# A MoE decoder layer on one core: eleven weight slots in the first expert round, and a last pair of its own

## The diff under test

- **Slots.** The first round has DEPTH = 11 slots (`FIRST_SLOT_OF`): six in `ring`, five in `arena`, which grows from 12 rows to 14. Further rounds keep eight. Rows are renumbered (`ROWS`), and small tiles (probs, pT, causal, bias_parts, selT, bias_rows, the router's tables) are folded into one tile `small` and rows 3 and 6.
- **Order of loads.** Expert chunk 0 is issued ahead of mixing chunk 10, chunk 1 ahead of 13 (behind a wait for the scans, `h_ready`), 2 and 3 behind mixing chunk 19, 4 when 15 is used, 5 when 17 is, 6 and 7 when 18 is, and 8 on when 19 is. From chunk 11 on each waits for chunk n - 11.
- **Finer chunks.** In the first two chunks, and in the last pair's chunks 6 to 11, one chunk holds one k of both experts (w2: one m), so PE waits for one chunk at a time; `w1_used` also counts at k = 0 of the first pair.
- **Straight code.** In the first round SP's loads and PE's pairs are written out (16 pairs) and not looped; ACT and DVE loop over 15 and have the last pair apart.
- **Last pair.** No gather and no biases for a next pair. x is put on the banks H by four float32 matmuls with the identity, two after m = 0 and two after m = 1 (`x_on_banks`), and the last scatter adds to it. The first half of Y goes by yH and yL, the second in float32 as `y_whole`. In w2 the half is now the outer loop and kk the inner.
- **End.** ACT sums squares of three quarters from PSUM, DVE of one; the round count is read before the pairs; the final scaling is done by ACT (first halves) and DVE (second halves), POOL has none; ACT issues two output transfers. `fnb` is loaded by SP behind the last weights.
- **Two small loads.** `n2b` (512 KB) and `rw` (128 KB) are issued by ACT after the loop over the merged products instead of before it.

```diff
+DEPTH = 11
+FIRST_SLOT_OF = [(10, 6, 5, 8, 7, 2, 0, 3, 1, 4, 9)[n % DEPTH] for n in range(EP * PAIR_CHUNKS)]
+FINE_FROM = W1_CHUNKS - 2
+FINE_TO = 2
...
-        arena = sb("arena", [P, 12, ROW])
+        arena = sb("arena", [P, 14, ROW])
...
             for first, col in enumerate(columns_of):
+                if first == CH_Y + 2:
+                    next_expert_load(1)
+                if first == CH_AP - 1:
+                    sp_.wait_ge(h_ready, DC)
+                    next_expert_load(2)
                 mix_chunk(first, w_in[0][:, col:col + NB])
...
+            wait_mix_chunk_used(sp_, CH_AP - 1)
+            next_expert_load(4)
+            wait_mix_chunk_used(sp_, CH_AP + 1)
+            load_biases(sp_, slice(0, 2))
+            next_expert_load(5)
+            wait_mix_chunk_used(sp_, CH_RP + 1)
+            next_expert_load(6)
+            wait_mix_chunk_used(sp_, CH_O)
+            next_expert_load(8)
+            wait_mix_chunk_used(sp_, CH_O + 1)
+            next_expert_load(EP * PAIR_CHUNKS)
+            load_final_scale(0)
...
+            def first_load(n):
+                i, j = divmod(n, PAIR_CHUNKS)
+                if n >= DEPTH:
+                    wait_used(*divmod(n - DEPTH, PAIR_CHUNKS))
+                if (i == 0 and j < FINE_TO) or (i == EP - 1 and j >= FINE_FROM):
+                    load_fine(FIRST_SLOT_OF[n], j, i)
+                else:
+                    load(FIRST_SLOT_OF[n], j, i)
...
+            def x_on_banks(t):
+                for half in range(2):
+                    mm(H[2 * t + half][:, :], ident[:], xs[:, t, half * NB:(half + 1) * NB], start=True, stop=False)
+
+            def last_scatter(r):
+                pe.wait_ge(yL_out, (r + 1) * 2 * EP + 1)
+                for t in range(TT):
+                    mm(H[2 * t][:, :], selT[:, t, :], yH[:, 0:NB], start=False, stop=False)
+                    mm(H[2 * t][:, :], selT[:, t, :], yL[:, 0:NB], start=False, stop=True).then_inc(x_full, 1)
+                pe.wait_ge(yL_out, (r + 1) * 2 * EP + 2)
+                for t in range(TT):
+                    mm(H[2 * t + 1][:, :], selT[:, t, :].bitcast(fp32), y_whole[:, :],
+                       start=False, stop=True).then_inc(x_full, 1)
...
+                if isinstance(r, int):
+                    for i in range(EP - 1):
+                        pair(i, i % 2)
...
+                pair(EP - 1, 1, last_pair=True)
+                last_scatter(r)
...
             wait_mix_chunk_used(act, CH_AP + 1)
-            act.dma_start(rw, router_w[0].rearrange("(k p) e -> p k e", p=P)).then_inc(rw_in, 16)
             act.dma_start(rb, router_b[0].partition_broadcast(P)).then_inc(rb_in, 16)
-            act.dma_start(n2b, norm2_scale[0].partition_broadcast(P)).then_inc(norms_in, 16)
...
+            wait_mix_chunk_used(act, CH_RP + 1)
+            act.dma_start(n2b, norm2_scale[0].partition_broadcast(P)).then_inc(norms_in, 16)
+            act.dma_start(rw, router_w[0].rearrange("(k p) e -> p k e", p=P)).then_inc(rw_in, 16)
...
+                for q, (t, half) in enumerate(((0, 0), (0, 1), (1, 1))):
+                    act.wait_ge(x_full, r * 2 * TT + (1, 3, 4)[q])
+                    fn(unread[:, t, half * NB:(half + 1) * NB], H[2 * t + half][:, :],
+                       ACT.Square, accum_out=sumsq[:, t, half:half + 1]).then_inc(squares_summed, 1)
...
+            v.tensor_tensor(stat[:, 0:TT], sumsq[:, :, 0], sumsq[:, :, 1], ALU.add).then_inc(sum_ready, 1)
+            v.tensor_tensor(scaled_x[:, 1, 0:NB], scaled_x[:, 1, 0:NB], fnb[:, 0:NB], ALU.mult)
```

More of the change, by code:

```diff
@@ L377, in _, with load @@
                                   G0 + G_STEPS.index(s) * 2 * P)
[L378 to L392, removed]
+            def load(s, j, i):
+                dst = slot(s)
                 if j < W1_CHUNKS:
@@ L468, in load_round @@
                 load_rest(r, EP // 2 - 1, 0)
[L469 to L479 removed]
+                load_first(r, EP // 2 - 1, 0, of_last=True)
@@ new lines, in load_round, with next_expert_load @@
+                load_rest(r, EP // 2 - 1, 1, last=True)
+                load_final_scale(r)
+            def next_expert_load(until):
+                for n in range(loaded[0], until):
+                    if n % PAIR_CHUNKS == SLOTS and n // PAIR_CHUNKS < EP - 1:
+                        sp_.wait_ge(bias_ready, n // PAIR_CHUNKS + 1)
+                        load_biases(sp_, bass.ds(n // PAIR_CHUNKS * 2 + 2, 2))
+                    first_load(n)
+                loaded[0] = until
+            loaded = [0]
@@ new lines, in _ @@
+            for first, w in ((CH_AP, w_attn_proj), (CH_RP, w_rec_proj), (CH_O, w_out)):
+                for j in range(2):
+                    mix_chunk(first + j, w[0][:, j * NB:(j + 1) * NB])
+            wait_mix_chunk_used(sp_, CH_AP - 1)
+            next_expert_load(4)
+            wait_mix_chunk_used(sp_, CH_AP + 1)
+            load_biases(sp_, slice(0, 2))
+            next_expert_load(5)
+            wait_mix_chunk_used(sp_, CH_RP + 1)
+            next_expert_load(6)
+            wait_mix_chunk_used(sp_, CH_O)
@@ L1160, in expert_round @@
                     act.wait_ge(slot_gated, g + 1)
-                    for half in range(2):
+                    if last_pair:
+                        fn(warm[:], eps[:], ACT.Sqrt)
+                    for half in range(1 if last_pair else 2):
                         act.wait_ge(y_full, g * 2 + (half + 1))
@@ L1558, in expert_round @@
                                                ALU.mult, ALU.subtract).then_inc(yL_out, 1)
-                add_back((u0 + 1 + EP * G0_PAIR, u1 + 1 + EP * G1_PAIR), last=True)
-            expert_round(0)
-            further_rounds(dve, expert_round)
-            mean_square(0)
-            mean_square(1)
+                    if last_pair:
+                        dve.wait_ge(y_full, g * 2 + 2)
+                        v.tensor_scalar(y_whole, Y[1][:, :], slot_gate[:, 0:1],
+                                        None, ALU.mult).then_inc(yL_out, 1)
@@ new lines, in expert_round @@
+                with dve.Fori(0, EP - 1) as i:
+                    pair(i)
+                pair(EP - 1, last_pair=True)
+                dve.wait_ge(x_full, r * 2 * TT + 2)
+                v.tensor_copy(scaled_x[:, 1, 0:NB], H[2][:, :]).then_inc(x_squared, 1)
+                dve.wait_ge(x_squared, r * 2 + 1)
+                v.tensor_tensor_reduce(out=unread[:, 1, half(0)], in0=scaled_x[:, 1, 0:NB],
+                                       in1=scaled_x[:, 1, 0:NB], scale=1.0, scalar=0.0, op0=ALU.mult,
+                                       op1=ALU.add, accum_out=sumsq[:, 1, 0:1]).then_inc(x_squared, 1)
```

390 lines of the change are left out of this document (229 added, 161 removed).

## What the kernel has to compute

```python
xn = rmsnorm(x, norm1_scale)
x = x + hybrid_mixer(xn, ...)      # attention with forget gates, RG-LRU, gates, w_out
xn = rmsnorm(x, norm2_scale)
logits = xn @ router_w + router_b  # 32 experts, the top 4 of each token
for each expert e, tokens tok, gates g:
    h = xn[tok] @ w1[e] + b1[e]                  # w1[e]: 1024 x 2048, 8 MB
    y = clamped_swiglu(h) @ w2[e] + b2[e]        # w2[e]: 1024 x 1024, 4 MB
    acc[tok] += y * g
return rmsnorm(x + acc, final_norm_scale)
```

## Baseline

| | us |
|---|---|
| median of 3 runs | 1244.42 (1240.85 to 1248.24) |
| the profiled execution's own time | 1239.55 |
| its span in the profile | 1237.8 |

### Profiler output for the unedited kernel

The page is one execution under the profiler, slowest core; times in us unless marked ns, Lnnn a source line. Parts: engine busy times, 40 slices in busy tenths (PEclk is TensorE's granted clock), DMA queues, the critical chain, the costliest instruction groups (busy, mean ns, idle before and its releaser), DMA issues.

```text
span 1237.8 us, 15347 instructions
## 1 busy us (share of the span) xinstructions
PE 1134.1 (92%) x6050; PEld 610.7 (49%) x6050; DVE 401.9 (32%) x700; ACT 268.0 (22%) x445; POOL 75.6 (6%) x69
## 2 busy tenths in 40 slices
PE   6999999999999998988898989989998989898985
PEld 5998999976434343433434343434343434343442
DVE  6996866664221222121212111111112212122123
ACT  6567665332101020101011010101010202020101
POOL 1000015100000000000000000000000000000000
PEclk9999999998999999999999999999999999999998
DMA  8535325587999999999999999999999999999992
GB/s 258 205 137 204 126 87 194 178 346 297 427 427 426 428 429 428 428 428 427 429 428 426 429 427 429 425 430 426 427 427 426 429 428 427 426 429 425 430 425 94
DMA packets 55608, 449.40 MB, mean 363 GB/s; under 512 B 8180, under 2 KB 10316, under 8 KB 31000
## 3 DMA queue, kind: packets, MB, share of 16 engines
q1 hardware_dynamic: 54104, 447.76, 87.2%
q10 hardware_dynamic: 1472, 1.20, 0.3%
HBM read 447.89 MB, written 1.05 MB: 363 GB/s over the span
## 4 chain that ended last, share of the span: by engine, by line
PE 60%; DMA 34%; DVE 3%; ACT 2%; issue 1%; SPq 1%; DVEq 0%; ACTq 0%
PE bank L893 18%; DMA arena<-in_moe_w 17%; DMA ring<-in_moe_w 16%; PE bank L845 14%; PE bank L803 6%; PE bank L578 5%; PE bank L580 5%; PE bank L579 5%; PE bank L772 2%; PE bank L875 1%; ACT arena L1138 1%; DMA ring<-in_w_out 1%; DVE low_w L1226 1%; ACT high_w L965 1%; PE bank L645 1%
## 5 line engine op out<-in xcount | busy, mean ns | idle before, releaser
L845 PE MATMUL bank<-ring,arena 128*64 128x512 f32 x1536 | 470.0, 610 | 72.7 <-DMA ring<-in_moe_w 38.0
L845 PEld LDWEIGHTS bank<-ring,arena 128*64 128x64 f32 x1536 | 149.7, 140 | 356.8 <-issue 356.8
L845 PE MATMUL bank<-arena 128*64 128x512 f32 x512 | 235.9, 613 | 0.0
L893 PE MATMUL bank<-ring,arena 128*64 128x512 f32 x768 | 230.1, 597 | 0.0
L1153 ACT ACTIVATE arena<-arena 128x512 f32<-128x512 f32 x32 | 20.2, 630 | 542.6 <-DVE arena L1535 542.6
L893 PEld LDWEIGHTS bank<-ring,arena 128*64 128x64 f32 x768 | 67.7, 137 | 132.3 <-issue 130.3
L1557 DVE SCALAR_TENSOR_TENSOR yL<-bank,slot_gate,yH 128x512 fp32r<-128x512 f32 x32 | 24.0, 751 | 289.6 <-ACT yH L1163 288.9
L893 PE MATMUL bank<-arena 128*64 128x512 f32 x256 | 115.0, 597 | 0.0
L578 PE MATMUL bank<-xnH,high_w 128*128 128x256 f32 x384 | 111.3, 290 | 0.0
L580 PE MATMUL bank<-xnH,low_w 128*128 128x256 f32 x384 | 108.6, 283 | 0.0
L579 PE MATMUL bank<-xnL,high_w 128*128 128x256 f32 x384 | 108.6, 283 | 0.0
(11 more groups left out here) (216 smaller groups left out, 1051.5 us busy)
## 6 DMA issues: line engine op xcount, KB each, us to landing
ring<-in_moe_w SPq DMA_DIRECT2D x144, 2048.0 KB, 26.1
arena<-in_moe_w SPq DMA_DIRECT2D x48, 2048.0 KB, 29.7
ring<-in_w_in SPq DMA_DIRECT2D x13, 2048.0 KB, 8.4
ring<-in_w_attn_proj SPq DMA_DIRECT2D x2, 2048.0 KB, 7.6
ring<-in_w_rec_proj SPq DMA_DIRECT2D x2, 2048.0 KB, 7.9
ring<-in_w_out SPq DMA_DIRECT2D x2, 2048.0 KB, 8.6
ring<-in_w_in SPq DMA_DIRECT2D x2, 1024.0 KB, 6.7
arena<-in_x SPq DMA_DIRECT2D x2, 512.0 KB, 3.8
```

The lines of the kernel that those rows point to most:

```text
L845: last = mm(H[b][s, :], xgT[:, k, s], w[e][:, k % 2, b * NB:(b + 1) * NB], start=False, stop=(k == W1_CHUNKS - 1))
L893: last = mm(Y[half][s, :], actT[:, k, s], w[e][:, k % 4, half * NB:(half + 1) * NB], start=False, stop=(k == DC - 1))
```

## Timing with the edit

Change in run time: -1.7%.

| | before | changed |
|---|---|---|
| median of the comparison runs, us | 1243.94 (1240.85 to 1248.24) | 1223.53 (1222.09 to 1224.31) |
| the profiled execution's own time | 1239.55 | 1223.95 |
| its span | 1237.8 | 1222.1 |

The ratio is 0.9832, 95% interval 0.9801 to 0.9863: 20.4 us faster on the medians, where 22.9 were forecast (1221.5). Measured once more beside other kernels it was 0.9842 (0.9826 to 0.9858). The two profiled spans differ by 15.7 only: the profiled execution of before took 1239.55, less than any of the four behind its median, while that of the changed kernel lies among its four.

The account below looks back on a forecast made before the run. The expert weight stream was taken to bound the kernel; -14.7 - 0.3 + 0.5 + 1.1 - 3.7 - 5.8 = -22.9 us, from a median of 1244.42 to 1221.5, range 1213 to 1231.

Parts of the forecast that it names:

- What bounds the kernel: From 318 to 1208 us the expert weight stream sets the pace; three more early chunks gain 14.7 us.
- Straight code and the deeper queue: Written-out pairs add 0.49 MB of code, +1.1 us; rival of 11 slots slowing the stream: 1244 us, chance 0.06.
- the slower rival: In the expert pairs PE waits for its written-out code, 62 us a pair instead of 58.8: 1266 us, chance 0.05.
- the terms that it keeps, -0.3 and +1.1: -0.3 us for the earlier first slot release less the dry spell; +1.1 us for code fetched through the stream.
- n2b later: Norm's scale issued later in the mixing stage lands at 271.2, delaying PE's transposes: +0.5 us; late-scale rival 1226.4, chance 0.12.
- the limit that the prediction had set as a sign of being wrong: The prediction called itself wrong if the weight stream restarted later than 305 us.
- rw "has until 281.4": Router's weights, behind the norm's scale, are needed only at 281.4, since the logits follow unit 3 of w_out; no cost.
- First release: At pair 0, k = 0 frees a slot, restarting the stream 3.4 us earlier; with 3.1 lost afterwards, -0.3 us.
- The dry spell: After chunks 11 and 12 are through at 313.0, the stream waits for k = 3's release: 3.1 us lost.
- Last pair: the term mis-sized: From the last w1 landing through w2, 23.6 us instead of 27.3: -3.7, with identity matmuls at 0.5 each.
- The end: After the last w2 matmul, 9.9 us: change -5.8, ends -7.2 and -2.5; below 10.5 was the expected sign.
- rival 2: At the end, DVE or ACT's branch past the further-round body waits for code, about 3.2 us: 1224.7, chance 0.10.

Follow-up runs that it names:

- its run: Changed kernel with the first two chunks loaded one expert each, so the first slots come free after k = 1: 1224.28 us, 0.5 slower.
- the run with the 19.9 us stall: Changed kernel with expert chunks 0 and 1 issued behind mixing chunk 19 instead of into the mixing stage: 1248.70 us, ratio 1.0051 to the kernel before.

## Review

### Why the prediction was right, point by point

**The sum: closer than its terms.** The sum was made on the profiled execution of before: a span of 1214.9. The profiled span is 1222.1, 7.2 more. Of that, 2.0 lie ahead of the first expert matmul (2.5 us later than before, 0.5 forecast); 2.4 between it and k = 4 of the last pair (11.5 us less, 13.9 forecast); and 2.8 from there to the end (6.7 less, 9.5 forecast), which are the identity matmuls and the tail below. On the medians the forecast is only 2.5 to 3.5 us too good. The difference is the base: the execution of before that was read is 4.9 us faster than the median on which the forecast was put, and the changed kernel's is not. That 1223.5 came out so near to 1221.5 is in part luck.

**What bounds the kernel: shown.** The stream sets the time up to the last pair's w1. The eight-slot run gives 14.6 us for three chunks against 14.7. The five chunks after 275 were through at about 301.5, inside the 300 to 302 that was forecast.

**Straight code and the deeper queue.** The 0.46 MB agree with the 0.49 worked out, and no wait of PE has its own code as releaser. PE starves nowhere, so the slower rival is out, and the eight-slot run puts the queue's depth out. The rate from 320 to 1190 is 427 GB/s in the changed kernel, with eleven slots and with eight, against 428 in the one profile of before: 0.2% is 2 us, of which 1.1 is the code itself. In the table the eight-slot run is 2.8 us longer than before, where the terms that it keeps, -0.3 and +1.1, make 0.8. With the kernel before spread over 7 us from run to run, one profile of it cannot say whether the missing 2 us are straight code or that execution, and no run puts the loops back. That stays open.

**n2b later: the mechanism right, its passing on missed.** x1 was expected at 271.2 and its first product started at 271.27; the wait of the transposes was put at 0.5 and was 0.80, in the second profile 0.52. The step that failed is the next one: I let the delay pass through unchanged. It arrived at the first expert matmul as 2.5 in the first profile and as 0.2 in the second. The first release came at 304.5 and at 302.2, where 302.5 follows from the forecast; in the first of them the stream restarted at about 305, which is the limit that the prediction had set as a sign of being wrong. Between the wait and the first expert matmul lies a stretch at half the clock whose length varies from execution to execution, and the sum had no term for it.

**rw "has until 281.4": right by luck.** I dismissed the router's weights in one clause, by their deadline and with no landing time beside it. They landed 6 us early. Two more chunks in the queue made PE wait 19.9 us for the same load. The Trainium skill, page "DMA: Bandwidth & Descriptors", section "Queues, rings and completion order", says that each DMA engine goes round-robin between the queues with work, a packet at a time. By that the small load has its turn whatever the stream does; the measured 47.2 us for 128 KB goes against taking it as a promise of bytes. By the code's access patterns the pieces are 128 bytes each and the stream's 2 to 16 KB, so equal turns would be far from equal shares. That explanation is argued from the sizes, and no run changes the size of the pieces; the 9.1, 14.5 and 47.2 us are measured.

**First release.** The dry spell was put at 3.1 and was 2.1 us. That an earlier release pays little while the next one is late fits the 0.5 of its run and the 1.5 to 2.0 of its trace, where 3.4 less 2.1 is 1.3.

**Last pair: the term mis-sized.** I put an identity matmul at 0.5 us, from 3.98 / 32 = 0.124 for 128 columns. But the gather has 16 matmuls in the code and 32 in the profile: a float32 matmul is two rows there. x_on_banks(0), two matmuls, shows as x4 in 1.98 (1.91 to the start of what follows), so one is 0.96, the upper end of my bounds (1.0). Four cost 3.8 and not 2.0, and the two for y_whole 1.73 and not 1.0. For the same reason m = 3 never waited for its chunk: I had PE behind the stream by 0.4 us, it was by more. One more step is off by a little: k = 6 was to be done before chunk 7 lands. PE never waited for chunk 7. It lands at about 1185.6 by the estimate from the landing of chunks 4 and 5, and k = 6 was over at about 1186.2.

**The end.** Forecast 9.9 from the last matmul of w2; it took 10.8 (1211.3 to 1222.1), the 0.7 of y_whole's matmuls being most of the miss. That is also above the 10.5 that the prediction had set as a limit. The final scale, issued at 1189.76, landed 16.8 us later, 7 us ahead of its use, so its cover held. The chain of the changed kernel:

```profile
1211.29 0.43 PE bank L892
...
1212.42 1.73 PE bank L896 x4
...
1214.90 0.06 DVEq L353
```

The branch past the further rounds takes 0.06 us, DVE's next instruction starts at 1215.11, 0.15 behind it, and nothing waits for code there: rival 2 is out. The Trainium skill, page "Runtime: NRT & Kernel Launch", section "Instruction fetch mechanics", ties a fetch, and a stall for it, to a taken branch out of the loaded window. Some 32 KB did move in 1214 to 1217, but no such stall is on this chain.

### What to carry to other kernels

When a stream of transfers bounds a kernel, count the chunks that are in before the first slot is released, and price each at its transfer time; then look for the first place near the end where no transfer is a releaser any more, because from there on only the engine's own chain counts. Every small load issued near a saturated stream needs a landing time of its own in the sum, and is best issued before the stream. Before multiplying a mean from a profile, divide the count of rows by the count of instructions in the code. Profile the same program twice before reading a cause out of a difference between two profiles, and compare stretches that begin and end at the same events.

### What the runs showed of the hardware that was not expected

- One 128 KB load of 128-byte pieces landed in 9.1 us before the stream, in 14.5 beside a stream with a pause, and in 47.2 beside one without. A 512 KB load of 4 KB rows, issued just ahead of it, took 10.8 and 10.2 in the last two cases.
- The same program twice, at the same time within 0.3 us, had a granted clock of 0.77 and of 0.94 in 295 to 305 and its first expert matmul at 300.84 and at 298.52. In the run with the 19.9 us stall the clock stayed at 0.50 through a window in which PE did nothing.
- A float32 matmul of 128 x 128 x 512 took 0.96 us at full clock, as two rows of the profile.
- Eight and eleven chunks of 2 MB in flight gave the same 427 GB/s.
